# First transfers reordered and repacked, and norm sums moved, in a two-layer hybrid backbone on eight cores

## The edit

Eleven small constant inputs become one DRAM tensor `pack`, loaded by one transfer; `mconst` and `efree` become one tensor `tab`. X is held in one SBUF tensor for each block, and `xT`, `w_ada`, `w_in_ext`, `w_ff1` and `w_ff2` are laid out in DRAM so that what one transfer takes is contiguous on each partition. The two queues issue their first transfers in another order and with other waits. The pieces 0 to 3 of the modulation become steps of the plan, with the norm sums of blocks 0 and 1 among them, and the norm sums and scalings of later blocks stand at other places of the plan.

```diff
+def ahead_of(main, states, nrm):
+    n = 3 if nrm and nrm[0][0] == "P" else 0
+    free = [None] * ((len(nrm) + 2) // 3)
+    return nrm[:n] + [s for s in merge(main, states, nrm[n:] + free) if s]
@@ mix_plan
     if l == 0:
-        out += norm_sums(0, "mix") + norm_parts(0, "mix") + norm_sums(1, "mix")
+        out += [("A", 0)] + norm_sums(0, "mix") + [("A", 1), ("A", 2)] + norm_sums(1, "mix") + [("A", 3)] + norm_parts(0, "mix")
...
         if l == 0:
-            nrm = [("G", b + 2, i, "mix") for i in range(4) if b < 3]
-            if b == 0:
-                out += norm_parts(1, "mix")[0:3]
-                nrm = norm_parts(1, "mix")[3:8] + nrm
-            elif b < 4:
-                nrm += norm_parts(b + 1, "mix")
+            nrm = norm_parts(b + 1, "mix") if b < 4 else []
+            if b == 1:
+                nrm = norm_sums(2, "mix") + nrm
+            if b in (1, 2):
+                nrm += norm_sums(b + 2, "mix")
...
-        out += merge(main, states(b - 1) if b else [], nrm)
+        if l == 0 and b == 0:
+            out += main[0:2] + merge(main[2:], nrm)
+        else:
+            out += (ahead_of if l == 0 else merge)(main, states(b - 1) if b else [], nrm)
...
-        if l == 0 and b < 3:
-            out += [("E", b + 2, "mix")] + ([("A", 3 + b)] if b else [])
+        if l == 0 and b in (1, 2):
...
@@ build_nc, layouts (w_ff1, w_ff2 and xT likewise)
-    w_ada_d = din("w_ada", [2, D, 6144])
+    w_ada_d = din("w_ada", [2, 12, 128, 4096])
+    pack_d = din("pack", [128, 188])
-    w_in_d = din("w_in_ext", [2, D, 1760])
+    w_in_d = din("w_in_ext", [2, 128, 8 * 1728])
-    X = alloc("X", [128, 8, T], F32)
+    X = [alloc("X%d" % b, [128, 8, n], F32) for b, (_, n) in enumerate(BLK)]
@@ pe_program, dve_program
-        for j in range(4):
-            ada(0, j, j)
@@ pool_program: ahead of the memsets of the constants
+        ada(0, 0)
+        ada(0, 1)
@@ pool_program: behind them
+        ada(0, 2)
+        ada(0, 3)
+        first_weights(0)
         load("perm", 0, perm[:, :], perm_d)
-        for j in range(4):
-            ada(0, j)
-        e.wait_ge(*s.at("X1", 0))
-        first_weights(0)
         load("bands", 0, bands[:, :], bands_d)
         e.wait_ge(*s.at("X3", 0))
         ada(0, 4)
@@ sp_program
-        for out, in_ in ((cc[:, :, :], cc_d.rearrange("p (k w) -> p k w", w=2)), (lgt[:, 0:16], logit_d), ...):
-            e.dma_start(out=out, in_=in_).then_inc(*s.up("consts", 0, 16))
+        e.dma_start(out=pack[:, :], in_=pack_d).then_inc(*s.up("consts", 0, 16))
         load_tables(0)
         load_x(0)
+        load_values(0)
+        load_x(1)
+        e.wait_ge(*s.at("dve", ("Wv", 0)))
+        load_rope(0, "k", 1)
         e.wait_ge(*s.at("wada03", (0, 3)))
-        load_x(1)
         load_x(2)
-        load_values(0)
-        e.wait_ge(*s.at("Wu", 0))
         load_x(3)
+        e.wait_ge(*s.at("wada04", (0, 4)))
+        load_x(4)
```

More of the change, by code:

```diff
@@ L294, in din @@
         return nc.dram_tensor(name, list(shape), F32, kind="ExternalInput").ap()
-    xT_d = din("xT", [D, T])
-    cc_d = din("cc", [128, 16])
-    w_ada_d = din("w_ada", [2, D, 6144])
[L299 to L302, removed]
-    w_in_d = din("w_in_ext", [2, D, 1760])
-    qn_d = din("qnorm", [128, 4])
-    kvn_d = din("kvnorm", [128, 2])
+    xT_d = din("xT", [128, 8 * T])
+    pack_d = din("pack", [128, 188])
+    w_ada_d = din("w_ada", [2, 12, 128, 4096])
+    w_in_d = din("w_in_ext", [2, 128, 8 * 1728])
     w_uq_d = din("w_uq_ext", [2, 256, 1024])
     w_ukv_d = din("w_ukv_ext", [2, 128, 1024])
-    logit_d = din("logit", [128, 16])
-    logit2_d = din("logit2", [128, 8])
     wpoolT_d = din("wpoolT", [2, 128, 256])
-    psc_d = din("pscale", [128, 4])
     perm_d = din("perm", [128, 320])
     w_out_d = din("w_out", [2, D, D])
-    w_ff1_d = din("w_ff1", [2, D, 4096])
-    w_ff2_d = din("w_ff2", [2, 4096, D])
+    w_ff1_d = din("w_ff1", [2, 8, 128, 4096])
+    w_ff2_d = din("w_ff2", [2, 8, 128, 4096])
     ropeR_d = din("ropeR", [4, 128, 1024])
@@ L319, in build_nc @@
     bands_d = din("bands", [128, 704])
-    mconst_d = din("mconst", [128, 4 * 128])
-    efree_d = din("efree", [128, 2 * 128])
-    ecol_d = din("ecol", [128, 2])
+    tab_d = din("tab", [128, 6 * 128])
     outT_d = nc.dram_tensor("outT", [D, 2048], F32, kind="ExternalOutput").ap()
@@ L378, in build_nc, with packed @@
     top = base[0]
+    def packed(c0, a, b):
+        return pack[:, c0:c0 + a * b].rearrange("p (a b) -> p a b", a=a)
+    cc, lgt, bT = packed(0, 8, 2), pack[:, 16:40], packed(40, 2, 48)
+    gmix, gmlp, gfin = packed(136, 2, 8), packed(152, 2, 8), pack[:, 168:176]
+    qn, kvn, psc, ecol = packed(176, 2, 2), pack[:, 180:182], packed(182, 2, 2), pack[:, 186:188]
     def at(off, name, shape, dt):
@@ L423, in build_nc @@
     wada0 += [at(87424, "wadaC", [128, 8, 512], BF16)]
-    mconst = at(83328, "mconst", [128, 4, 128], F32)
-    efree = at(85376, "efree", [128, 2, 128], F32)
+    tab = at(83328, "tab", [128, 6, 128], F32)
+    mconst, efree = tab[:, 0:4, :], tab[:, 4:6, :]
     mtmp = at(86400, "mtmp", [128, 2, 128], F32)
@@ L482, in last_tile, with w_in @@
         return i, 4 * jobs[i][0].index(g) + 3
+    def w_in(l, c0, c1):
+        return w_in_d[l, :, 8 * c0:8 * c1].rearrange("p (k n) -> p k n", k=8)
     def mod(l, vi, c, w):
@@ L488, in xup @@
         t0, n = BLK[bi]
-        return e.scalar_tensor_tensor(out=X[:, oc, t0:t0 + n], in0=src, scalar=mod(l, gvi, oc, 1 if bi == 0 else 0),
-                                      in1=X[:, oc, t0:t0 + n], op0=ALU.mult, op1=ALU.add)
+        return e.scalar_tensor_tensor(out=X[bi][:, oc, 0:n], in0=src, scalar=mod(l, gvi, oc, 1 if bi == 0 else 0),
+                                      in1=X[bi][:, oc, 0:n], op0=ALU.mult, op1=ALU.add)
     QB = [[0, 1, 2, 3, 4], [1, 2, 3, 4]]
@@ L592, in mix @@
                     p = st[2]
+                    if l == 0 and op == "ks" and bi == 1 and p == 0:
+                        e.wait_ge(*s.at("perm", 0))
                     e.wait_ge(*s.at("act", ("raw" + op[0], l, bi, p)))
@@ L668, in mix @@
                     gp = st[2]
+                    if l == 0 and bi == QB[0][0] and gp == 0:
+                        e.wait_ge(*s.at("bands", 0))
                     free(b)
@@ L949, in squares @@
                 last["sq"] = ("norm", nm, bi)
-            act(sqn[:, 2 * i:2 * i + 2, 0:n], X[:, 2 * i:2 * i + 2, t0:t0 + n], AF.Square).then_inc(*s.up("act", ("sq", nm, bi, i)))
+            act(sqn[:, 2 * i:2 * i + 2, 0:n], X[bi][:, 2 * i:2 * i + 2, 0:n], AF.Square).then_inc(*s.up("act", ("sq", nm, bi, i)))
         def roots(nm, bi, b):
@@ L972, in tables @@
         def tables(l):
-            e.wait_ge(*s.at("mconst", l))
-            e.wait_ge(*s.at("efree", l))
+            e.wait_ge(*s.at("tab", l))
             for d_ in range(2):
@@ L1236, in squares @@
                     e.wait_ge(*s.at("pool", ("vones", l)))
-            x2 = X[:, 2 * i:2 * i + 2, t0:t0 + n]
+            x2 = X[bi][:, 2 * i:2 * i + 2, 0:n]
             tt(sqn[:, 2 * i:2 * i + 2, 0:n], x2, x2, ALU.mult).then_inc(*s.up("dve", ("sq", ("mlp", l), bi, i)))
@@ L1246, in mix @@
                     ada(0, st[1], b)
+                    if st[1] == 1:
+                        centre(0)
+                    elif st[1] == 3:
+                        ada_a(0, 0)
                     continue
@@ L1249, in mix @@
                     part(("mix", l), st[1], st[2], tmpn)
-                    if l == 0 and st[1] == 1 and st[2] == 7:
-                        centre(0)
                     continue
@@ L1447, in pool_program, with load, ada @@
     def pool_program(e, s):
+        def load(name, key, out, in_):
+            e.dma_start(out=out, in_=in_).then_inc(*s.up(name, key, 16))
+        def ada(l, j):
+            slot = wada1[j % 2][:, :, :] if l else slot0(j)[:, :, :]
+            load("wada%d%d" % (l, j % 2 if l else min(j, 6)), (l, j), slot,
+                 w_ada_d[l, j].rearrange("p (k n) -> p k n", k=8))
+        ada(0, 0)
+        ada(0, 1)
         e.memset(ident[:, :], 0.0).then_inc(*s.up("pool"))
@@ L1456, in pool_program @@
         e.memset(epsb[:, 3:4], 0.0).then_inc(*s.up("pool", "consts"))
[L1458 to L1464, removed]
         def first_weights(l):
-            wi = w_in_d[l].rearrange("(k p) n -> p k n", p=128)
-            load("Wk", l, Wk[:, :, :], wi[:, :, 256:512])
-            load("Wu", l, Wvu[:, :, 256:512], wi[:, :, 1440:1696])
+            load("Wk", l, Wk[:, :, :], w_in(l, 256, 512))
+            load("Wu", l, Wvu[:, :, 256:512], w_in(l, 1280, 1536))
         def mix(l):
-            wi = w_in_d[l].rearrange("(k p) n -> p k n", p=128)
             for st in RPLAN[l]:
@@ L1478, in mix @@
                         e.wait_ge(*s.at("pe", ("vu", l, NT - 1)))
-                        load("Wcq", l, Wcq[:, :, :], wi[:, :, 1024:1280])
+                        load("Wcq", l, Wcq[:, :, :], w_in(l, 1024, 1280))
                     elif what == "lk":
```

(68 more changed lines are left out.)

23 lines of the change are left out of this document (6 added, 17 removed).

## What the kernel has to compute

```python
mod_x = (jax.nn.silu(c) @ w_ada[l] + b_ada[l])[:, None, :]     # w_ada: (2, 1024, 6144)
mod_c = jax.nn.silu(c_ctx) @ w_ada[l] + b_ada[l]
sh1, sc1, g1, sh2, sc2, g2 = jnp.split(mod_x, 6, axis=-1)
hx = modulate(rmsnorm(x, norm_mix[l]), sh1, sc1)               # h * (1 + scale) + shift
hc = modulate(rmsnorm(h, norm_mix[l]), csh1, csc1)
ox, oc = token_mix(hx, hc, w_in[l], ...)   # retention, latent attention, pooling, w_out
x = x + g1 * ox
x = x + g2 * sq_relu_mlp(modulate(rmsnorm(x, norm_mlp[l]), sh2, sc2), w_ff1[l], w_ff2[l])
# the same for h with the context's modulation, in layer 0 only; at the end rmsnorm(x, norm_final)
```

## Baseline

| what | value |
|---|---|
| time, median of 3 runs | 2242.36 us (2240.66 to 2290.74) |
| the profiled execution, time / span | 2241.29 us / 2239.8 us |
| spans of the eight cores | 2226.7 to 2239.8 us |
| TensorE (PE) busy | 1986.2 us, 89% |
| ScalarE (ACT) busy | 1119.4 us, 50% |
| VectorE (DVE) busy | 1092.3 us, 49% |
| DMA, mean over the span | 49 GB/s written, 109.40 MB |
| chain that ended last | PE 75%, ACT 9%, DVE 6%, issue 5%, DMA 5% |

### One profiled run, no edit

How to read it: one execution, slowest core, us unless ns; L and a number is a source line. 1 busy time by engine, 2 the same in 40 slices (tenths; PEclk the granted TensorE clock), 3 DMA queues, 4 the chain that set the end, 5 groups by cost and what they waited for, 6 DMA issues and landing times.

```text
span 2239.8 us, 40758 instructions; the slowest of 8 cores (2226.7 to 2239.8 us)
## 1 busy us (share of the span) xinstructions
PE 1986.2 (89%) x14778; PEld 996.3 (44%) x14778; DVE 1092.3 (49%) x1884; ACT 1119.4 (50%) x1374; POOL 188.8 (8%) x243
## 2 busy tenths in 40 slices
PE   1678788999989999999998877889999999999996
PEld 0234334555545455554544433345555444444442
DVE  1466666122235545656555655722213554555554
ACT  2544457989885311112355234589999542111132
POOL 1013241000000000000000312300000000000000
PEclk9899989999999999999999988899999999999998
DMA  9813202420052175543100321210002304222012
GB/s 164 187 37 74 38 31 48 77 39 2 2 79 36 26 106 83 80 72 57 29 1 10 62 54 32 59 20 2 2 2 30 66 1 76 38 38 39 1 70 81
DMA packets 85950, 109.40 MB, mean 49 GB/s; under 512 B 8128, under 2 KB 62912, under 8 KB 85504
## 3 DMA queue, kind: packets, MB, share of 16 engines
q0 software_dynamic: 67968, 71.05, 21.5%
q1 hardware_dynamic: 17792, 35.75, 5.0%
HBM read 169.18 MB, written 8.39 MB: 79 GB/s over the span
## 4 chain that ended last, share of the span: by engine, by line
PE 75%; ACT 9%; DVE 6%; issue 5%; DMA 5%; POOL 0%; DVEq 0%; ACTq 0%; POOLq 0%; SPq 0%
PE psS L545 55%; PE psO L545 8%; PE psT L545 7%; ACT PT L926 6%; PE psO L830 4%; DMA wadaA<-w_ada 2%; DVE X L489 1%; DVE tmpn L1171 1%; DMA Wk<-w_in_ext 1%; ACT sqn L926 1%; DVE psS L1142 1%; DMA X<-xT 1%; DMA WpTf<-wpoolT 1%; PE psT L548 0%; DMA wadaC<-w_ada 0%
## 5 line engine op out<-in xcount | busy, mean ns | idle before, releaser
L926 ACT ACTIVATE PT<-psS 128x1536 bf16<-128x1536 f32 (+1 forms) x392 | 532.9, 1478 | 50.5 <-PE psS L545 47.5
L545 PE MATMUL psS<-h,W 128*128 128x512 bf16 (+1 forms) x1980 | 428.8, 370 | 5.3 <-DVE h L1142 5.3
L545 PE MATMUL psS<-H,W 128*128 128x512 bf16 (+1 forms) x1976 | 417.3, 367 | 2.0 <-DVE X L489 1.7
L489 DVE SCALAR_TENSOR_TENSOR X<-psS,modT,X 128x512 f32<-128x512 f32 (+1 forms) x456 | 315.2, 717 | 147.1 <-PE psS L545 141.0
L926 ACT ACTIVATE rl<-psS 128x512 f32<-128x512 f32 (+1 forms) x247 | 141.4, 574 | 484.6 <-PE psS L545 478.8
L545 PE MATMUL psS<-qTh,kTm 128*128 128x512 bf16 (+1 forms) x1168 | 315.6, 378 | 27.7 <-ACT PT L926 22.8
L1142 DVE TENSOR_TENSOR h<-rl 128x512 bf16<-128x512 f32 (+1 forms) x288 | 190.4, 661 | 247.9 <-ACT rl L926 247.7
L545 PEld LDWEIGHTS psS<-h,W 128*128 128x128 bf16 x1980 | 194.4, 99 | 217.1 <-issue 9.7
L545 PEld LDWEIGHTS psS<-H,W 128*128 128x128 bf16 x1976 | 193.1, 98 | 211.9 <-issue 3.4
L830 PEld LDWEIGHTS psO<-vaug,PT 128*128 128x128 bf16 x4640 | 188.7, 98 | 117.0 <-issue 46.5
L830 PE MATMUL psO<-vaug,PT 128*128 128x65 bf16 x4640 | 205.4, 194 | 18.1 <-DVE otok L1142 12.0
(11 more groups left out here) (279 smaller groups left out, 1900.9 us busy)
## 6 DMA issues: line engine op xcount, KB each, us to landing
W<-w_ff POOLq DMA_DIRECT2D x32, 1024.0 KB, 11.2
wadaB<-w_ada POOLq DMA_DIRECT2D x12, 1024.0 KB, 11.0
X<-xT SPq DMA_DIRECT2D x4, 2048.0 KB, 13.7
rope<-ropeR SPq DMA_DIRECT2D x16, 512.0 KB, 3.3
outT<-ost SPq DMA_DIRECT2D x32, 256.0 KB, 2.4
wadaC<-w_ada POOLq DMA_DIRECT2D x6, 1024.0 KB, 9.4
wadaA<-w_ada POOLq DMA_DIRECT2D x4, 1024.0 KB, 26.6
rope<-ropeP SPq DMA_DIRECT2D x8, 512.0 KB, 3.6
```

Of the source, the lines that this page charges most:

```text
L489: return e.scalar_tensor_tensor(out=X[:, oc, t0:t0 + n], in0=src, scalar=mod(l, gvi, oc, 1 if bi == 0 else 0), in1=X[:, oc, t0:t0 + n], op ...
L545: return e.matmul(out, lhsT, rhs, start=start, stop=stop)
L926: return e.activation(out=out, in_=in_, func=func, **kw)
```

## Forecast, written ahead of the run

The prediction took the first 70 us as bound by transfers; 15 us from Wk's earlier arrival, 5 us from the value weights' wait, 1 or 2 us elsewhere, less perhaps 2 us for a scaling, made about 20 us: 2222 us, range 2204 to 2234.

## Timing with the edit

About level: a run takes 0.15% more time than it did.

| kernel | time, median of 20 runs | range | ratio to before, 95% interval |
|---|---|---|---|
| before | 2242.26 us | 2239.39 to 2513.61 us | 1 |
| changed | 2246.35 us | 2243.58 to 2522.9 us | 1.0015 [1.0008, 1.0022] |

The kernel became 0.15% slower, about 3.4 us, where about 20 us less were forecast.

The account below looks back on a forecast made before the run.

Parts of the forecast that it names:

- the first product with Wk: `k` of block 0, behind three transfers in a row; forecast when Wk lands, 54 us instead of 68.7, 15 us gained.
- the scaling at 2 us: First stretch: the scaling of block 0 now stands behind the last modulation piece, which may take 2 us.
- the layout brings no bytes per second: Transfers: no gain in bytes per second from the layout, engines already full with pieces of 2 KB a row.
- only the order saves: First 70 us: two links exist only through order; reordered queues at the same 276 GB/s bring Wk 15 us earlier.
- The DMA share of 1.03: Between 5.4 and 41.4 us: DMA engines taken as full, while TensorE works 3 us of 36.
- TensorE's wait of 6.4 us for the value weights: First 70 us: the wait for the value weights' cast mostly goes, worth 5 us.
- TensorE is busy only 12 of the 21 us: The stretch behind the start: TensorE has idle time there, so little of the gain should be handed back.
- the way to the other side: Slower case: transfers delay the last piece beyond the order's saving, and later-queued X of blocks 2 to 4 stalls sums: 2252 us.
- 1 or 2 us elsewhere: MLP weights, off the chain: wider transfers give 1 or 2 us where w_in is waited for.

## Afterwards

### Why the prediction was right about the start and wrong about the time

The main cause of the measured outcome: in the changed plan TensorE's sums of squares wait for ScalarE, because the squares of the block after next stand behind the scalings of the next block. With the new transfers, the new layout and every norm step at its old place the kernel had a ratio of 0.9940 to the kernel before, about 13 us less. With that one order reversed in it, the ratio was 1.0012, about 3 us more, so the order cost 16 us, nearly all of it between 76 and 169 us, and took away more than the new transfers and the layout had brought. The changed kernel, with all norm steps moved, has 1.0015.

Point by point:

- Said: the first product with Wk waits in a row for the modulation pieces, X of block 1 and Wk, and in the new order it will come when Wk lands, at 54 us instead of 68.7. The number is near, the path is another. On core 0 this product, the first `k`, came at 55.7 us instead of 69.0; over the eight cores the median went from 66.3 to 55.3 us, a gain of 11 where 15 were forecast. Wk had landed at 51.3 us already. TensorE waited 6.4 us for the scaling of block 0, which the new plan puts behind the fourth modulation piece, and that piece landed at 47.9 us instead of 41.3, as more transfers ran beside it (medians of the eight cores: 37.0 us with the new layout and the old queue order, 46.5 us with the new order). The forecast had put the scaling at 2 us.
- Said: the layout brings no bytes per second, as the DMA engines are already full; only the order saves. Wrong. With the new layout, the packed constants and the old order, the first `k` came 6.3 us earlier and the time fell by 0.50% [0.30, 0.69]. The order of the queues, with the pieces among the sums, added 4.8 us at the first `k`, of which 4.4 are left at the first scores, where the attention starts; the time of the two kernels (0.9940 against 0.9950) can't be told apart. The DMA share of 1.03 said that the engines were occupied, not that they moved as much as they can: the packets of the GpSimd queue took 21.5% of the span before and 19.0% after, for the same 71.05 MB. That the sum came near the measured start was luck: no gain by layout and too much by order were opposite errors. The Trainium skill, page "DMA: Bandwidth & Descriptors", section "Specifications", puts the smallest transfer for line rate at 512 B or more. The pieces before were 2 KB a row as read and 1 KB as written, both above that figure, and the queue's packets still took 12% less time once they were longer and contiguous.
- Said: TensorE's wait of 6.4 us for the value weights goes, worth 5 us. Only its name went. The value products of block 0 need the pool-input weights (Wu) too, and those landed at 66.8 us (median), 3 us sooner than before, 16 us behind Wk, while X of blocks 2 and 3 was in flight: TensorE waited 8.4 us for them. The lead fell from 11.0 us at the first `k` to 8.9 at the first value product.
- Said: TensorE is busy only 12 of the 21 us behind this stretch, so little will be handed back. This is the step that failed and that decided the sign: the moved norm steps were put at nothing. TensorE's idle time there said nothing of the order of ScalarE, VectorE and TensorE, which all go through one list of steps, and I didn't lay the new list beside the old one. From `k` of block 1 to the first product with Wlk, behind the `k` of block 4, the kernel before takes 79.2 us and the changed one 96.5 us. So 17.3 us were lost where little was forecast. With the old transfers and the new places of the norm steps the stretch takes 95.9 us, so the new transfers don't make the loss.
- Said, as the way to the other side: blocks 2 to 4 of X come later and stall the sums. The sums did stall, 12.4 us on the slowest core, but X was not the reason: X of blocks 2, 3 and 4 landed at 60.2, 67.0 and 92.1 us (medians) where the kernel before had 59.3, 78.4 and 91.7. With the same queue order and the old norm places the sums of block 3 ran without a wait, and the kernel was 0.6% faster than the one before.
- Said: 1 or 2 us elsewhere. Nothing contradicts it: from the first scores to the end 1874.1 us became 1872.0 us, but from one execution each that isn't clear of the noise.

How one order costs 16 us, read on core 5: in the kernel with the new transfers and the old places ScalarE has the root of block 2's sums at 78.0 us, and VectorE's first scaled rows (`tmpn`) come only at 84.5 us. In that gap ScalarE does the four squares of block 3, from 77.9 to 82.8 us with two copies among them, and TensorE's sums of block 3 run at 89.0 us without a wait. With the squares behind the scalings, the first scaling comes 4.8 us sooner (79.8 us), but the last one ends no sooner (94.3 against 93.6 us), as VectorE's other steps stand between them. The squares and the copies of the values follow, the sums come at 99.8 us, and `k` of block 2 behind them comes at 102.7 us instead of 92.9 (medians of the eight cores). In the changed kernel the squares and sums of block 2 come late as well, its scalings run from 87.3 to 96.5 us, the squares of block 3 are done at 101.2 us, and TensorE stands 12.4 us; its `k` of block 2 comes at 110.2 us. Between 76 and 170 us TensorE waits 17.9 us for squares in the changed kernel, 10.2 us with the one order reversed, and never with the squares ahead.

The stand goes with a lower clock: the granted clock was 1.00 from 84 to 89 us, and 0.50, the level of 1.2 GHz, from 101.5 to 105 us, right behind the stand. Eight sums there took 3.57 us where the same eight take 1.89 us at the full clock of 2.4 GHz. Between 70 and 120 us the mean was 0.77 (0.86 in the kernel before). These are the windows of core 5 for the changed kernel, for the new transfers with old norm places, and for the latter with the squares behind (length, busy us and instructions of PE, PEld, DVE, ACT and POOL, granted clock, DMA share, GB/s):

```profile
76.00:170.00 94.00, 66.25 (x426) 29.34 (x425) 51.33 (x120) 43.98 (x65) 5.01 (x14) 0.82 0.24 61
```

```profile
76.00:170.00 94.00, 75.77 (x546) 36.21 (x545) 59.03 (x145) 46.57 (x74) 15.78 (x33) 0.93 0.35 78
```

```profile
76.00:170.00 94.00, 68.40 (x429) 30.02 (x428) 51.44 (x122) 41.09 (x62) 7.25 (x16) 0.85 0.26 65
```

The second does 546 TensorE instructions in the time in which the changed kernel does 426, and one takes 139 ns in the mean instead of 156. An estimate from these two rows: 17 ns times 426 is 7 us of the loss by the lower clock, the rest by standing. The mix of instructions isn't quite the same, so it is rough.

The parts don't simply add. In the changed kernel, moving TensorE's sums of blocks 3 and 4 behind the value products, with the squares left behind the scalings, gave 8.9 us of the stretch back. On top of it, putting squares and sums of block 2 early gave no more (the Wlk product at 163.2 us against 162.2), and merging all steps evenly instead lost 8.6 us again. Why even merging hurts while the squares are late wasn't tried further. Nor was the changed plan with only its squares moved ahead, so that this mends it is argued from the reverse run and from its 17.9 us of waits for squares, not shown. The reversed order also brings the scalings forward among ScalarE's copies, and how much of the 16 us that alone is stays open.

### What to carry to other kernels

Where every engine follows one list of steps, a change of that list is costed by the list: write the old and the new order of each in-order engine side by side, and ask of each wait what independent work used to fill it. Squares that need only X belong in the gap in which ScalarE waits for a root and for VectorE, not behind the work that this gap produces. A gain at the start of a kernel counts only at the next point where nothing can be handed back, so read the arrival times at several such points. And measure layout, order and placement apart: here the layout gained 0.5%, the order of the transfers 4 us at the first scores with nothing clear in the time, and the placement lost 0.75%.

### What the runs showed of the hardware

The DMA engines were shown full (share 1.03) with rows of 1 to 2 KB, and yet with rows contiguous on each partition and packed constants they wrote 13% more in the first 60 us (174 against 197 GB/s on core 0, with more uncast bytes in the second), and the fourth modulation piece landed at 36.5 instead of 41.3 us. A busy share near 1 doesn't say that longer packets are useless. The GpSimd queue's packets for the same 71.05 MB fell from 67968 to 16736, and their time by 12% (21.5% to 19.0% of the span).

A short stand of TensorE cost twice: 12.4 us of waiting, and then eight products in 3.57 us where they take 1.89 at full clock. The granted clock was 0.50 (1.2 GHz) right behind the stand and 1.00 (2.4 GHz) ahead of it; the mean of the stretch from 70 to 120 us, 0.77 on core 5, mixes the two levels.
